# Projection tiles of a later stage made inside the attention steps of an encoder layer

**Profiler page.** One profiled execution on the slowest core, in us unless ns is written; L12 is line 12 of the kernel. 1 busy time (PEld: TensorE's weight loads), 2 busy tenths in 40 slices (PEclk: granted clock), 3 DMA queues, 4 the chain that ended last, 5 costly groups with the idle time before them and its releaser, 6 DMA issues. The chain is left out here.

```text
span 4674.6 us, 50598 instructions
## 1 busy us (share of the span) xinstructions
PE 3809.2 (81%) x17580; PEld 2788.3 (60%) x17580; DVE 2888.6 (62%) x5552; ACT 1496.4 (32%) x2161; POOL 1266.7 (27%) x1080
## 2 busy tenths in 40 slices
PE   1889999699995898698666654389999999999996
PEld 1656666478775677587555543256666666665553
DVE  5666766401334431479677876877777777776665
ACT  3444444243433213411465561022222222221211
POOL 0000000000001000000000224667677767675442
PEclk9989999699995899699888877689999999999998
DMA  3000000087982226410245669899999999999996
GB/s 133 25 19 25 23 18 16 28 300 276 349 324 108 90 90 244 167 48 18 91 126 159 207 193 307 283 385 401 391 396 399 399 388 405 395 403 376 369 364 248
DMA packets 383399, 1050.26 MB, mean 225 GB/s; under 512 B 33264, under 2 KB 102256, under 8 KB 380016
## 3 DMA queue, kind: packets, MB, share of 16 engines
q0 software_dynamic: 153504, 567.35, 32.2%
q1 hardware_dynamic: 180960, 338.52, 21.1%
q10 hardware_dynamic: 48752, 142.10, 7.8%
HBM read 901.56 MB, written 146.28 MB: 224 GB/s over the span
## 5 line engine op out<-in xcount | busy, mean ns | idle before, releaser
L2280 POOL DMA_INDIRECT ex_v_rows<-peer_v_dram,expert_of x512 | 625.5, 1222 | 293.4 <-PE psum L2509 147.3
L2412 DVE TENSOR_TENSOR y<-y,psum 128x512 f32<-128x512 f32 x512 | 349.8, 683 | 379.8 <-PE psum L384 377.2
L382 PE MATMUL psum<-in_hi 128*128 128x512 f32 x1024 | 422.0, 412 | 67.0 <-ACT sc_gelu_t L2029 52.2
L2272 POOL DMA_INDIRECT ex_u_rows<-u_rows_scratch,expert_at x352 | 396.1, 1125 | 268.7 <-DVE dots L2405 176.7
L2405 DVE CUSTOM_DVE_ANT_1 ex_u_rows<-ex_u_rows,y 128x1024 f32<-128x1024 f32 x352 | 429.8, 1222 | 57.1 <-DMA ex_u_rows<-u_rows_scratch,expert_at 41.5
L382 PE MATMUL psum<-in_hi,v_hi 128*128 128x512 f32 x1024 | 430.6, 421 | 0.2 <-issue 0.2
L383 PE MATMUL psum<-in_lo,in_hi 128*128 128x512 f32 x1024 | 408.5, 399 | 0.0
L384 PE MATMUL psum<-in_hi,in_lo 128*128 128x512 f32 x1024 | 406.8, 397 | 0.0
L383 PE MATMUL psum<-in_lo,v_hi 128*128 128x512 f32 x1024 | 406.0, 396 | 0.0
L384 PE MATMUL psum<-in_hi,v_lo 128*128 128x512 f32 x1024 | 404.8, 395 | 0.0
L1047 POOL DMA_DIRECT2D gates_ada<-w_adaT_dram x16 | 8.7, 541 | 1363.2 <-PEq L532 931.4
(11 more groups left out here) (369 smaller groups left out, 8276.9 us busy)
## 6 DMA issues: line engine op xcount, KB each, us to landing
y<-peer_v_dram SPq DMA_DIRECT2D x128, 512.0 KB, 8.4
front_r_in<-peer_uT_dram SPq DMA_DIRECT2D x96, 512.0 KB, 4.8
u_rows_scratch<-front_r_out ACTq DMA_DIRECT2D x96, 512.0 KB, 5.3
route_scratch<-sc_stage SPq DMA_DIRECT2D x32, 1024.0 KB, 10.4
g<-route_scratch SPq DMA_DIRECT2D x128, 256.0 KB, 6.2
sc_u_raw<-peer_uT_dram SPq DMA_DIRECT2D x48, 512.0 KB, 4.8
y<-peer_uT_dram ACTq DMA_DIRECT2D x40, 512.0 KB
ex_u_next<-peer_uT_dram ACTq DMA_DIRECT2D x40, 512.0 KB
```

What stands on the lines that cost most here:

```text
L382: pe.matmul(out, w_hi, x_hi, start=start, stop=False)
L2272: pool.indirect_dma_start(u_rows[:, r], None, every_u, bass.IndirectOffsetOnAxis(ap=expert_at[:, n // P, n % P:n % P + 1], axis=0)).then_i ...
L2280: pool.indirect_dma_start(v_rows[:, r * LANES + lane], None, every_v, bass.IndirectOffsetOnAxis(ap=expert_of[:, m // 32, t:t + 1], axis=0) ...
L2412: dve.tensor_tensor(to, to, ps[:, n % 4], ALU.add).then_inc(added, 1)
```

**Old kernel.**

| what | value |
| --- | --- |
| median of 3 executions | 4668.48 us (4663.53 to 4678.07) |
| span of the profiled execution | 4674.6 us |
| TensorE matmul busy | 3809.2 us (81% of the span) |
| VectorE, ScalarE, GpSimd busy | 2888.6, 1496.4, 1266.7 us |
| attention stage, until the first low weights of `front` | until 936.3 us |
| `front`, first to last matmul start | 938 to 1395 us |
| window 1020 to 1080 us, inside `front` | TensorE busy 60.00 of 60 us, 322 matmuls, granted clock 1.00, DMA share 0.89 |
| TensorE's waits from 90 to 900 us, longest | 34.5 us in 14 times on `att_prob`, 30.4 us once on `att_w_lo_t`, 17.1 us in 7 times on `att_a_lo_t`, 9.5 us in 7 times on `att_map` |

**Reference program.**

```python
h = rms_norm(x, g_pre_mix[l]) * (1.0 + sc1) + sh1
p = h @ w_in[l]
q, k, v, z, gates = jnp.split(p, SPLITS, axis=-1)
...
o = diff_attention(q, k, v, lam)              # softmax of map 0 minus lam * softmax of map 1, times v
o = rms_norm(o, g_subln[l]) * (1.0 - lambda_init)
y_attn = o.reshape(B, S, V_COLS) @ w_attn_branch[l]
sg = spatial_gating(jax.nn.gelu(z), gmlp_ln_g[l], gmlp_ln_b[l], w_spatial[l], b_spatial[l])
y_gmlp = sg @ w_gmlp_branch[l]
gate_a, gate_g = jnp.split(jax.nn.sigmoid(gates), 2, axis=-1)
mix = (gate_a * y_attn + gate_g * y_gmlp) @ w_out[l]
x = x + gt1 * rms_norm(mix, g_post_mix[l])
```

**Patch.** The 24 tiles of u and of the two gates leave `front`, which keeps the eight tiles of zv. The attention makes them, half a tile in six of a head's eight steps, in the bank that also takes the product with v, and stores them raw; the second product with v moves into the first step of the next head. The loop over pairs of heads is written out. GELU of u is applied in the spatial stage, the sigmoid in the branch projections. The spatial result stays on the chip and no longer goes through a scratch buffer. The 128 chunks of `peer_u` are spread as 5, 4, 4 and 3 a tile over `front`, the two branch projections and the output projection, and the late conditioning moves into the output projection. The barrier between the output projection and the residual norm goes. The branch projections hold one gate buffer instead of two.

```diff
+ROWS_FRONT, ROWS_ATTN, ROWS_SPAT, ROWS_OUT = (5, 0), (4, 5 * KT), (4, 9 * KT), (3, 13 * KT)
...
+        SIDE = [(ZU0, self.u_scr, 0), (GA0, self.gate_scr, 0), (GG0, self.gate_scr, KT)]
+        FILLED = {1: (0, 0), 2: (0, 1), 3: (1, 0), 5: (1, 1), 6: (2, 0), 7: (2, 1)}
+        PROJECTS = {0: 0, 1: 1, 2: 2, 3: 3, 5: 4, 7: 5}
+        PREPARES = {1: 0, 2: 1, 3: 2, 4: 3, 6: 4}
+        EARLY = {0: KK, 2: QQ, 4: VV}
+        LATE = {0: 0, 2: 1, 5: 2}
+                    def out(h, b):
+                        n = h * BPH + b
+                        if n == 0:
+                            return
+                        if b in FILLED:
+                            f, half = FILLED[b]
+                            to = SIDE[f][1][SIDE[f][2] + h, :, cols(half)]
+                        elif b == 4:
+                            to = self.o_scr[h, :, cols(0)]
+                        else:
+                            to = self.o_scr[h - 1, :, cols(1)]
+                        act.wait_ge(out_summed, n + 1)
+                        if n > 2:
+                            act.wait_ge(stored[n % 2], 16 * ((n - 1) // 2))
+                        act.activation(o[:, n % 2], o_acc, ACT.Copy).then_inc(out_copied, 1)
+                        act.wait_ge(out_copied, n + 1)
+                        act.dma_start(to, o[:, n % 2]).then_inc(stored[n % 2], 16)
...
+                    def fill(h, b):
+                        f, half = FILLED[b]
+                        n = side_weights(h, f)
+                        pe.wait_ge(w_split, n + 1)
+                        if h == 0 and b == 1:
+                            pe.wait_ge(x_split, 6)
+                        pe.wait_ge(out_copied, h * BPH + b)
+                        for k in range(KT):
+                            last = self.product3(pe, o_acc, w_hi[:, n % 2, k], w_lo[:, n % 2, k], h_hi[:, k, cols(half)], h_lo[:, k, cols(half)],
+                                                 k == 0, k == KT - 1)
+                        last.then_inc(out_summed, 1)
...
+                    def body(h):
+                        g = h + 1
                         for b in range(BPH):
                             if b + 1 < BPH:
                                 scores(h, b + 1)
-                            elif g:
+                            elif g < HEADS:
                                 scores(g, 0)
-                            if g and b in PREPARES:
+                            if b == 0 and h:
+                                prepare(h, 5)
+                            if g < HEADS and b in PREPARES:
                                 prepare(g, PREPARES[b])
-                            if b == 4:
+                            if b in FILLED:
+                                fill(h, b)
+                            elif b == 4:
                                 times_v(h, 0)
+                            elif h:
+                                times_v(h - 1, 1)
                             turn(h, b)
-                            if g and b in PROJECTS:
...
-                def to_scratch(func, dst, begin, made_before):
-                    def act_out(act, j, s, acc, emptied):
-                        own = j - begin
-                        act.wait_ge(stored[s], (own + made_before) * 8 + (16 - 8 * s))
-                        act.activation(buf[:, s], acc, func).then_inc(emptied, 1)
-                        act.wait_ge(emptied, j + 3)
...
-                self.projection("front", a["w_in"], ZU0, h_hi, h_lo, TILES, pool_program=pool_program, rows=(3, 0), segments=[
-                    (0, KT, to_scratch(ACT.Gelu_apprx_tanh, self.u_scr, 0, 0), None),
-                    (KT, 2 * KT, zv_act_out, zv_dve_out),
-                    (2 * KT, TILES, to_scratch(ACT.Sigmoid, self.gate_scr, 2 * KT, KT), gates_dve_out)])
...
+            self.projection("front", a["w_in"], ZV0, h_hi, h_lo, KT, act_out=act_out, dve_out=dve_out, rows=ROWS_FRONT,
+                            sync_ahead=load_tables, dve_ahead=clear_total)
...
+                    def bend(j):
+                        act.wait_ge(u_loaded[j % 2], 16 * (j // 2 + 1))
+                        act.activation(u[:, j % 2], u[:, j % 2], ACT.Gelu_apprx_tanh).then_inc(u_bent, 1)
+                    def sg_high(j):
+                        act.wait_ge(gated, j + 1)
+                        act.activation(sg_hi[:, j], sg[:, j % 2], ACT.Copy).then_inc(sg_hi_done, 1)
...
+                    def sg_low(j):
+                        dve.wait_ge(sg_hi_done, j + 1)
+                        dve.tensor_tensor(sg_lo[:, j], sg[:, j % 2], sg_hi[:, j].bitcast(F32), ALU.subtract).then_inc(sg_split, 1)
...
-                act.activation(column(sg_hi, j), raw[:, s], ACT.Copy).then_inc(sg_hi_done, 1)
+                act.wait_ge(g_loaded, j * 16 + 16)
+                act.activation(gate[:], gate[:], ACT.Sigmoid).then_inc(g_bent, 1)
...
+            def ada_groups(dve, j):
+                for s in range(2):
+                    dve.wait_ge(ada_loaded[s], j * 16 + 16)
+                    dve.wait_ge(dotted, j * 2 + (s + 1))
+                    dve.tensor_tensor(products[:, s], ada[:, s], cb[:].unsqueeze(1).to_broadcast([P, 2, D]), ALU.mult).then_inc(multiplied, 1)
+                    dve.wait_ge(multiplied, j * 2 + (s + 3))
+                    dve.tensor_reduce(self.mod[:, bass.ds(j * 4 + (2 * s + MADE), 2)], products[:, s], AXX, ALU.add).then_inc(dotted, 1)
...
+            self.projection("out", a["w_out"], 0, m_hi, m_lo, KT, act_out=act_out, dve_out=dve_out, rows=ROWS_OUT, pool_program=pool_program,
+                            sync_ahead=load_c, act_ahead=bend_c, dve_ahead=clear_total, dve_before=ada_groups)
```

More of the change, by code:

```diff
@@ L66, in sb, with sb_right @@
         return ctx.enter_context(self.nc.sbuf_tensor(name, shape, dt))
+    def sb_right(self, ctx, name, shape, dt=F32):
+        return ctx.enter_context(self.nc.sbuf_tensor(name, shape, dt, side="right"))
     def sem(self, name):
@@ new lines, in build @@
+            with ExitStack() as mixing:
+                with ExitStack() as m:
+                    with ExitStack() as acts:
+                        hi = self.sb(acts, "in_hi", [P, KT, T], F32R)
+                        lo = self.sb(acts, "in_lo", [P, KT, T], F32R)
+                        with ExitStack() as rope_scope:
+                            self.cos = self.sb(rope_scope, "cos", [P, T])
+                            self.sin = self.sb(rope_scope, "sin", [P, T])
+                            self.rotate = self.sb(rope_scope, "rotate", [P, P])
+                            with ExitStack() as s:
+                                x = self.sb(s, "x", [P, KT, T])
+                                self.conditioning(x)
+                                self.rms_modulate("pre_mix", x, self.coef[:, 0:KT], self.mod[:, 0:KT], hi, lo)
+                                self.stage_end()
+                            self.attention(hi, lo)
+                            self.stage_end()
+                        self.gmlp_and_gates(hi, lo)
+                        self.stage_end()
+                        wide = self.sb_right(mixing, "mixed", [P, KT, T])
+                        m_hi = self.sb_right(m, "m_hi", [P, KT, T], F32R)
+                        m_lo = self.sb_right(m, "m_lo", [P, KT, T], F32R)
+                        self.branches(wide, hi, lo, m_hi, m_lo)
+                        self.stage_end()
+                    squares = mixing.enter_context(ExitStack())
+                    total = self.sb(squares, "out_total", [P, T])
+                    coefficients = self.out_projection(wide, m_hi, m_lo, total)
+                x1 = self.sb_right(mixing, "x1", [P, KT, T])
+                self.add_normed("mix", wide, self.coef[:, KT:2 * KT], self.a["xT"].rearrange("(k p) t -> p k t", p=P), x1,
+                                self.x1_scr.rearrange("k p t -> p k t"), total=total, squares_too=True, dve_first=coefficients)
+                squares.close()
+                acts = c.enter_context(ExitStack())
+                hi = self.sb(acts, "h2_hi", [P, KT, T], F32R)
+                lo = self.sb(acts, "h2_lo", [P, KT, T], F32R)
+                self.rms_modulate("pre_ffn", x1, self.coef[:, 2 * KT:3 * KT], self.mod[:, 3 * KT:4 * KT], hi, lo, summed_before=True)
+                self.stage_end()
@@ new lines, in build @@
+            lists = [far.enter_context(nc.sbuf_tensor(name, [P, NG, P], dt, side="right"))
+                     for name, dt in (("expert_at", U32), ("expert_of", U32), ("weight_of", F32))]
+            lists.append(far.enter_context(nc.sbuf_tensor("dots", [P, 2, P], F32, side="right")))
+            self.route(hi, lo, lists)
+            y = far.enter_context(nc.sbuf_tensor("y", [P, KT, T], F32, side="right"))
+            self.experts(hi, lo, y, *lists)
+            self.stage_end()
+            acts.close()
@@ L637, in attention, with bank @@
             zr = self.sb(c, "att_zr", [P, 2])
-            o = self.sb(c, "att_o", [P, HALF])
```

(190 more changed lines are left out.)

544 lines of the change are left out of this document (202 added, 342 removed).

**Forecast.** TensorE's in-order program was taken as the bound. Moved work cancels (minus 326, plus 267, plus 59 us); about 115 us of slack returns, less 5: 4558 us, 4520 to 4612 us 8 times in 10.

**After the run.** Run time went down by 2.2%.

The changed kernel took 4567.55 us (median of 4 executions, 4566.48 to 4574.73), the kernel before 4673.27 us beside it (4 executions, 4663.53 to 4678.83): the ratio is 0.9778, with a 95% interval of 0.9763 to 0.9792.

What follows compares the result with a forecast made beforehand.

Steps and rivals of the forecast that it cites:

- The work is only moved, and the gain is idle and slow-clocked time.: `front` minus 326 us, attention plus 267, projections plus 59: nothing won except attention's idle and slow-clocked time that moved matmuls absorb.
- About 120 us of slack, 115 us of it recovered.: In the attention, eight heads take 98 us each for 83 us of full-clock work; about 115 us should come back.
- A chunk of `peer_u` costs 1.05 us wherever it stands.: In `front` and projections: (14.3 - 11.1) / 3 = 1.05 us a chunk; `front` falls to 131 us, projections gain 59.
- About 5 us lost to the longer spatial stage and to crowded transfers in the output projection.: Behind the attention: longer spatial stage, and conditioning and chunk transfers crowding the output projection, take 5 us off the gain.
- The other side, moved half tiles that stand in the chain of scores, exponentials and map so that no wait shrinks, about 4685 us.: In the attention: moved matmuls shorten no wait and late chunks meet full transfer queues, about 4685 us; slower overall given 0.04.

**Why the prediction's time was right and two of its terms were not.**

The main cause: moving 24 projection tiles into the attention took 309 us out of the later stage `front` and lengthened the attention by only 113 us, because more than half of the 266 us of moved matmuls went into time in which TensorE had waited or run at the lower clock. Shown by taking the matmuls out of the changed kernel: with one matmul left of the 24 of each half tile, 255 us less work, the attention was only 89 us shorter. And by making them twice: 266 us more work made it 259 us longer, as nothing was left to absorb it. That a new order of the steps or the written-out loop did it is excluded: with the moved matmuls cut to one, their weight splits, copies and stores still there, an ordinary head took 102.4 us, more than the 95.8 us of the kernel before, and the whole attention 24 us more than before. Two smaller gains do belong to the rest of the change, as they are there without the moved matmuls: about 12 us at the start of the first head and about 12 us in the last head, of which 5.6 are a shorter wait for the first weights of `front`. How the gain divides between waits and the lower clock was not tested apart.

Point by point:

- **The work is only moved, and the gain is idle and slow-clocked time.** Held. An ordinary head of the kernel before had 6.8 us of waits and about 7 us lost to a granted clock of 0.93; after the change it has no wait and a clock of 1.00, and 33.2 us of new matmuls (an estimate from the distance of their starts) lengthen it by 19.5 us. At the two clock levels (1.2 and 2.4 GHz) the matmuls of a half tile start 0.43 and 0.227 us apart in these traces. The Trainium skill, page "TensorE: Matmul & The Clock Gate", section "Back-to-back issue gap", gives for a matmul of N columns by itself N / 1.2 ns when cold and N / 2.4 + 2.5 ns when warm, which for 512 columns is an estimate of 427 and 216 ns. By that the trace agrees at the lower clock and is 5% above at the full one. For a stream of weight loads and matmuls, as it stands here, the same section of the Trainium skill has about 131 ns at 512 columns; the trace differs with its 227 ns, and the measurement decides.
- **About 120 us of slack, 115 us of it recovered.** Too small: of 266 us the attention absorbed 153 (266 - 113). The failed step is the count of the slack, which took eight heads with 83 us of work each. The work of an ordinary head was right (82.1 us measured), but the last head projects nothing for a successor and has about 38 us less work (six half tiles and the preparations, an estimate by the durations that the prediction used); with it the same count gives 158 us of slack. It took 99.8 us before, at a clock of 0.58, and 87.8 us after. Its 33.2 us of new matmuls cost nothing: with one matmul left of each half tile it took 88.1 us, so its 12 us less are due to the rest of the change. That the last head runs at 0.56 had been named in the prediction and was not carried into the sum.
- **A chunk of `peer_u` costs 1.05 us wherever it stands.** This term was mis-sized. The 1.05 us came from a `front` that the prediction called saturated, though 16.0 us of waits for chunks were in it, 0.17 us for each of its 96; after the change 17.0 us fell on 40 chunks, 0.43 us each. After the change, with five chunks a tile instead of three, a chunk in `front` took (147.9 / 8 - 11.1) / 5 = 1.5 us, with 11.1 us for a tile's own matmuls, so the stage gave 309 us and not 326. The branch and output projections grew by 40.6 + 45.7 + 4.5 = 90.8 us and not 59. The cause in `front` is shown: two slots for loads and two for results are too few at this density. With five slots for both the stage fell from 147.9 to 128.9 us (142.8 to 150.9 us in four kernels with the same stage and two slots of both), where the forecast was 131; with more slots for the loads alone it stopped at 140.2. In the other stages the same waits stand in the trace (7.0, 15.2 and 12.5 us), but more slots were not tried there, and the cause of their growth stays open. The Trainium skill, page "Perfetto Trace Analysis", section "Optimization Strategy", says that a gap that keeps coming back on the engine that should be saturated can mean too few buffers for the next tile; the trace agrees, with 17.0 us in 12 waits for chunks in `front`, of which 3.3 us in one were left with five slots of both kinds.
- **About 5 us lost to the longer spatial stage and to crowded transfers in the output projection.** The first half held: all that lies outside the stages named grew by 3.4 us. The crowding was put too low: the output projection lost 8 chunks, by the forecast 8 us, and grew by 4.5 us, with 12.5 us of waits for chunks against 3.7 before. As the same output projection took 122.5 to 130.2 us in kernels that differ elsewhere, these 4.5 us are no exact figure. They are counted in the point above.
- **The other side, moved half tiles that stand in the chain of scores, exponentials and map so that no wait shrinks, about 4685 us.** It did not come: the waits did shrink to none in the ordinary heads.

So the forecast of 4558 us lay only 10 us below the measured 4567.55 us by luck, as two errors stood against each other: 38 us too little absorbed in the attention, and 49 us too little charged for the chunks (17 in `front`, 32 in the projections behind it). The terms of the forecast add up to 110 us less; the stages of the traces gave 101.5 us less, the medians 105.7.

**What to carry to other kernels.**

Work that depends on nothing nearby is best put where an in-order engine waits, ahead of the wait and not behind it. Here the filled waits went with a higher granted clock as well: 1.00 in an ordinary head, against 0.92 with the moved matmuls cut to one. Count the slack stage by stage, the odd ones (the last head, the first) by themselves, and add work until a second dose would cost its full length. When side transfers are packed more densely into fewer tiles, look whether their rings of slots still suffice, on the loading and on the storing side: here five slots of each instead of two took 19 us out of a stage of 147.9 us.

**What was not expected of the hardware.**

- A wait of 2.77 us came with 6 us of delay. With four of a head's six half tiles cut to one matmul, a step with a whole half tile took 15.9 us instead of 9.8, and this half tile ran its first 12 matmuls 0.43 us apart before the starts came 0.23 us apart again (granted clock of that step 0.79). With the step ahead of it the two took 0.8 us more than with both half tiles whole, although 23 matmuls were gone.
- The last head took 88.1 us with one matmul per moved half tile at a granted clock of 0.64, and 87.8 us with 24 at 0.93.
- In the same stretch of 60 us inside `front`, 306 GB/s were moved at a DMA share of 0.90 with two slots, which looked close to full, and 370 GB/s at 0.99 with five slots for loads and results.
